# Three tile pairs of the second block's input projection by seven products, with their sums on GpSimd

## The chip, the cores and the metric

One core of a Trainium2 chip runs the whole program. The metric is the device time of one execution in microseconds (us). TensorE multiplies, VectorE, ScalarE and GpSimd do the elementwise work, SyncE issues the loads of weights. All data are float32.

## What is computed

Two blocks run one after the other on a sequence of 256 tokens of width 1024, each with two layers. The change touches only the start of the second block's layers, the mixer's input projection:

```python
h = rmsnorm(x, attn_norm_w[l])
proj = h @ w_in[l]
(z, xbc, dt_raw, sc_b, sc_c, sc_h, q, k_c, v_c, k_s, v_s, k_w, v_w, g_nsa) = jnp.split(proj, split_at, axis=-1)
y_ssd = ssd_mixer(z, xbc, dt_raw, ...)
y_sc = sc_b * causal_dwconv(sc_c * sc_h, sc_conv_w[l])
y_nsa = nsa_mixer(q, k_c, v_c, k_s, v_s, k_w, v_w, g_nsa, cos, sin, ...)
x = x + jnp.concatenate([y_ssd, y_sc, y_nsa], axis=-1) @ w_out[l]
```

nsa_mixer rotates q and the keys (apply_rope_2), compresses the rotated keys and the values in windows, and takes scores of q against the selected keys (k_s) and the window keys (k_w). The projection has 1024 rows of weights and is cut into tiles of 128 output columns: sc 6 tiles, xbc 8, z 4, q 2, keys 2 (one holds k_c and v_c, one k_s and k_w), and 148 columns that are computed with tokens in the partitions.

## The kernel before

**Tiles.** Activations stand transposed: hT is 128 partitions by 8 chunks of 256 tokens. A tile of 128 output columns is eight matmuls of 128x256 (function `up`, L699), each of which the profile shows as two instructions, into one PSUM bank. The matmuls of tokens are L708, of scores L1410, of the compression L1426. All functions record the line of the helper, so `tt` is always L2114, `stt` L2117 and `ts` L2110 or L2111.

**Seven products.** In the first block and in both FFNs, pairs of tiles are computed by Strassen's scheme in Winograd's form. hT is cut in four blocks (two halves of the chunks, two halves of the tokens), the weights of two tiles also in four; four sums of weights and four of hT are made, and seven products of four matmuls of 128x128 take the place of eight products. There VectorE makes the weight sums (`make_sums`) and GpSimd or VectorE the others. Those matmuls are L995 and L1073.

**Weights.** SyncE loads slots of 1 MB in 128 partitions into a ring of four. Slot k is issued when slot k - 4 has been used (`Loader.slot`); the ring is thus four slots ahead of TensorE. The order is written out by hand: SLOTS2A, the tokens (TOK2), SLOTS2B, two slots of the compression, SLOTS2C, SLOTS2Z.

**Banks.** `Banks` is a queue of PSUM banks. `free(kind, releaser)` takes the oldest and makes TensorE wait until it was read, by the count of the semaphore of whoever reads it: dve_released or act_released. The queue has four banks while the first four sc tiles run (banks 4 and 5 hold the norm's sums and factors), and `banks.widen()` puts banks 4 to 7 at its head where hT is complete (`h_known`), before at the key tile. With eight banks, the order of use before is: 4, 5 for the keys, 6, 7 for the queries, the four others for two xbc tiles and the tokens, 4 and 5 for sc tiles 4 and 5, then two banks for each of the four groups of scores (128 and 256 columns wide, selected keys and window keys), beginning with 6 and 7.

**Order of the mixer before, by engine.**
TensorE (`mixer2`, L1364 on): sc 0 to 3 from xg, with the steps of the norm between (`norm_step`: row sums at L727, which go to VectorE and GpSimd, then the factors spread at L741, which wait for rstd_done); keys, queries, xbc 0 and 1, tokens, sc 4 and 5; scores; compression; xbc 2 to 7 with small work between; z.
VectorE: factors (`row_factors`, in the first layer `two_factors`), hT (`normed`), then each tile as it comes: xbc with four taps of a convolution, sc by a product, keys and queries by `rotated`, which needs the turned halves from ScalarE. Then the token tiles (L2895) and small sums of them, the windows of the compression (cmpX), sc 4 and 5, eight score tiles, maxima (`less_max`), the convolution of sc, the rest of xbc.
ScalarE: `exchange` turns the halves of each rotated tile into one of two buffers (L1667, L1668), waiting for turned_used from the third on. Then it doubles the keys (L1948 to L1953), takes the sigmoid of the gates, the softplus and an exponential of small tiles (L1648, L1721 to L1725, L1634), each behind a load of its table, and the exponentials of the first scores; then it copies the compressed tile (cmpG), which TensorE waits for ahead of the fold (L1432).
GpSimd: `power` (L1997) for the norms, one operation each. It has no other work in the mixer.

```python
            for l in range(DEPTH):
                power(rstd[:, :], ms[:, :], 2)
                power(rstd[:, :], ms[:, :], 2)
                if l:
                    power(rstd[:, :], ms[:, :], 2)
                ffn2_s(l)
```

## Time and profile before

| | |
|---|---|
| median of 3 runs | 2174.43 us (2174.03 to 2174.46) |
| profiled execution, own time | 2174.26 us |
| its span | 2172.2 us |
| instructions | 42320 |
| mean granted TensorE clock | 0.999 |
| busy: TensorE, its weight loads | 2164.0, 2065.3 us |
| busy: VectorE, ScalarE, GpSimd | 1436.5, 579.1, 249.6 us |

Matmuls are pipelined: the duration of one (0.38 us for 128x256) is longer than the distance between two, so speed is read from starts of rows. Idle time of an engine matters only where TensorE waits for it. "PEld" is TensorE's loading of weights, "SPq" SyncE's issues. The first layer of the second block's mixer runs from about 1488 to 1609 us, the second from 1825 on.

### The profile page before, as it was taken

To read this page: it belongs to the slowest core of one execution; us is meant where nothing else is said; L and a number is where in the kernel's file an instruction comes from. 1 tells how busy PE (TensorE), PEld (TensorE's weight loads), DVE (VectorE), ACT (ScalarE), POOL (GpSimd) and SP (SyncE) were. 2 spreads that over 40 slices of the span, in tenths; PEclk is the share of its full clock that TensorE was granted. 3 is DMA by queue.
4 is the path that set the end of the run, shared out by engine and by line. 5 is a ranking of instruction groups with operands and counts; after the bars stand their busy time and mean duration, and the time that the engine had idled before them with its cause. 6 is when DMAs were issued, how large, how long until landed. Compare 5 with 4: busy or idle time off the path is not lost.

```text
span 2172.2 us, 42320 instructions
## 1 busy us (share of the span) xinstructions
PE 2164.0 (100%) x16996; PEld 2065.3 (95%) x16996; DVE 1436.5 (66%) x3073; ACT 579.1 (27%) x1568; POOL 249.6 (11%) x426
## 2 busy tenths in 40 slices
PE   9999999999999999999999999999999999999998
PEld 8999998889999999999988999999889999889998
DVE  6774856686766566568476766664758774658775
ACT  2210233412121022004432222201425520434530
POOL 1110000000111011100000001100004430003440
PEclk9999999999999999999999999999999999999999
DMA  9556654443655566466543546555636646636653
GB/s 255 164 164 180 164 139 125 129 146 118 188 163 160 173 170 170 161 171 164 153 107 119 172 125 169 165 176 143 172 105 175 175 156 167 175 98 178 165 163 108
DMA packets 571596, 340.29 MB, mean 157 GB/s; under 512 B 45332, under 2 KB 567432, under 8 KB 571400
## 3 DMA queue, kind: packets, MB, share of 16 engines
q1 hardware_dynamic: 566736, 335.46, 54.8%
q8 instruction: 134, 2.20, 0.4%
q10 hardware_dynamic: 4392, 1.08, 0.2%
q0 software_dynamic: 272, 1.05, 0.1%
q14 instruction: 62, 0.51, 0.1%
HBM read 336.49 MB, written 1.05 MB: 155 GB/s over the span
## 4 chain that ended last, share of the span: by engine, by line
PE 90%; issue 6%; POOLq 2%; POOL 1%; DVE 0%; DVEq 0%; ACT 0%; ACTq 0%
PE bank L995 39%; PE bank L699 16%; PE bank L1073 16%; PE bank L767 4%; PE bank L708 3%; PE bank L1268 2%; PE bank L1235 1%; PE bank L1228 1%; POOLq L2070 1%; POOL arena L2072 1%; PE bank L1395 1%; PE bank L1120 1%; PE bank L870 1%; POOLq L2088 1%; PE bank L1237 0%
## 5 line engine op out<-in xcount | busy, mean ns | idle before, releaser
L995 PE MATMUL bank<-work,arena 128*128 128x128 f32 x3000 | 375.8, 275 | 0.0
L995 PEld LDWEIGHTS bank<-work,arena 128*128 128x128 f32 x3000 | 355.1, 192 | 0.0
L2114 DVE TENSOR_TENSOR arena<-ring 128x512 f32<-128x512 f32 (+1 forms) x410 | 281.8, 728 | 97.2 <-PE bank L1073 72.1
L995 PE MATMUL bank<-hT,ring 128*128 128x128 f32 x2352 | 310.7, 275 | 0.0
L995 PEld LDWEIGHTS bank<-hT,ring 128*128 128x128 f32 x2352 | 286.6, 192 | 0.8 <-DVE work L2114 0.2
L699 PE MATMUL bank<-hT,ring 128*128 128x256 f32 x1056 | 232.9, 380 | 0.0
L699 PEld LDWEIGHTS bank<-hT,ring 128*128 128x128 f32 x1056 | 199.1, 190 | 29.3 <-issue 2.4
L1073 PE MATMUL bank<-gates,arena 128*128 128x128 f32 x1584 | 216.1, 275 | 0.0
L1073 PEld LDWEIGHTS bank<-gates,arena 128*128 128x128 f32 x1584 | 196.2, 192 | 0.0
L995 PE MATMUL bank<-work,ring 128*128 128x128 f32 x1240 | 163.1, 275 | 0.0
L1606 ACT ACTIVATE hT<-xT 128x512 f32<-128x512 f32 x48 | 30.1, 629 | 467.1 <-DVE xT L2117 441.3
L2114 DVE TENSOR_TENSOR arena<-arena,ring 128x512 f32<-128x512 f32 (+1 forms) x205 | 141.7, 691 | 15.7 <-issue 0.4
L699 PE MATMUL bank<-xg,ring 128*128 128x256 f32 x672 | 150.7, 380 | 0.0
L995 PEld LDWEIGHTS bank<-work,ring 128*128 128x128 f32 x1240 | 150.6, 192 | 0.0
L2114 DVE TENSOR_TENSOR arena<-ring,arena 128x512 f32<-128x512 f32 (+1 forms) x205 | 140.0, 683 | 15.2
L699 PEld LDWEIGHTS bank<-xg,ring 128*128 128x128 f32 x672 | 125.4, 190 | 16.6 <-DVE xg L2110 0.8
L1073 PE MATMUL bank<-work,ring 128*128 128x128 f32 x1056 | 138.5, 275 | 0.0
L995 PE MATMUL bank<-hT,arena 128*128 128x128 f32 x1000 | 132.1, 275 | 0.0
L1073 PEld LDWEIGHTS bank<-work,ring 128*128 128x128 f32 x1056 | 128.0, 192 | 0.0
L995 PEld LDWEIGHTS bank<-hT,arena 128*128 128x128 f32 x1000 | 121.7, 192 | 0.0
L1997 POOL TENSOR_TENSOR small<-small 128x2 f32<-128x2 f32 x17 | 13.7, 809 | 891.4 <-DVE small L2111 686.5
L1753 ACT ACTIVATE topw<-bank 128x128 f32<-128x128 f32 x160 | 44.4, 277 | 194.2 <-PE bank L995 194.2
(378 smaller groups left out, 3112.2 us busy)
## 6 DMA issues: line engine op xcount, KB each, us to landing
ring<-in_ffn_w_gu SPq DMA_DIRECT2D x174, 512.0 KB, 5.2
ring<-in_w_in SPq DMA_DIRECT2D x126, 512.0 KB, 5.1
ring<-in_ffn_w_down SPq DMA_DIRECT2D x112, 512.0 KB, 4.5
ring<-in_ffn_w_up SPq DMA_DIRECT2D x84, 512.0 KB, 5.3
ring<-in_w_out SPq DMA_DIRECT2D x16, 1024.0 KB, 5.0
ring<-in_ca_w_kv SPq DMA_DIRECT2D x8, 1024.0 KB, 5.1
ring<-in_ffn_w_down SPq DMA_DIRECT2D x24, 256.0 KB, 2.9
ring<-in_w_in SPq DMA_DIRECT2D x20, 256.0 KB, 4.2
```

The costliest lines, as they stand in the source:

```text
L699: mm = pe.matmul(b[0:width, 0:S], view[:, c, a:a + width], src[:, c, :], start=(k == 0), stop=(k == C - 1))
L708: mm = pe.matmul(b[:, 0:width], src[:, c, t * P:(t + 1) * P], view[:, c, 0:width], start=(c == 0), stop=(c == C - 1))
L767: return pe.matmul(acc(m), view[0:r, k % 2, m * P:(m + 1) * P], self.src[0:r, self.order[k], :], start=(k == 0 and m % 2 == 0), stop=(k == ...
L870: mm = pe.transpose(b[:, a:a + P], p[:, t, h, k * P:(k + 1) * P], ident)
L995: mm = pe.matmul(out_, a[:, c, :], b_[:, c, :], start=(start and c == 0), stop=(c == 3), skip_group_check=True)
L1073: mm = pe.matmul(bank[4 * half + where_][:, S * part + P * m:S * part + P * (m + 1)], stat[name][:, k, P * m:P * (m + 1)], moving, start=( ...
L1120: mm = pe.matmul(b[p0:p0 + HD, S - w:S], v, pt[:, a:a + w], start=(k == 0), stop=(k == len(parts) - 1), skip_group_check=True)
L1228: mm = pe.matmul(b[:, 0:S], w[:, k, :], oT[:, k, :], start=(k == 0), stop=(k == 2))
L1268: mm = pe.matmul(out_, a[:, c, :], b_[:, c, :], start=(snap == 0 and c == 0), stop=(c == 3), skip_group_check=True)
L1606: ins = act.activation(hT[:, 2 * k:2 * k + 2, :], xT[:, 2 * k:2 * k + 2, :], ACT.Square)
L1753: act.activation(keep[:, k, :], src, ACT.Copy).then_inc(sem["snapped"], 1)
L2114: return v.tensor_tensor(out_, a, b, op)
```

## The change

The keys' tile pair, the queries' pair and the last sc pair (4 and 5) are computed by seven products (`pair_of`), each into two banks, x_ (four products of 128 columns) and y_ (three). GpSimd makes the four sums of hT into Th (`pair_turned`), the four sums of each pair's weights (`pair_sums`) into memN, xg and memN again, and adds the products up (`pair_adds`). ScalarE copies both banks to SBUF (`pair_copied`), and so releases them. VectorE then rotates the copies; xbc 0 and 1 come ahead of the keys, and the banks are widened there. On ScalarE the copies of the third pair come behind the exponential of anegs. On GpSimd the first pair's sums of the second layer stand ahead of the power of that layer's norm.

The core of the diff:

```diff
+        pair_aside = [ca(3, P) for _ in range(3)]
+        pair_places = [v_[:, :, :].rearrange("p (k two) s -> p k (two s)", two=2) for v_ in (memN, xg, memN)]
+        pair_kept = [yT[:, 0:2, :], yT[:, 2:4, :], scm[:, 4:6, :]]
-        SLOTS2A = [S2[0:2], S2[2:4], [KV2, KW2], Q2, X2[0:2]]
-        SLOTS2B = [S2[4:6]]
+        SLOTS2A = [S2[0:2], S2[2:4], X2[0:2]]
+        SLOTS2B = [[KV2, KW2], Q2, S2[4:6]]
...
                 for tiles in SLOTS2A:
                     ld.cols(io["w_in_2"], l, tile_parts(tiles), ("proj_done", len(tiles)))
+                for tiles in SLOTS2B[0:2]:
+                    ld.cols(io["w_in_2"], l, tile_parts(tiles), ("pair_done", 1))
                 ld.cols(io["w_in_2"], l, tok_parts(TOK2), ("proj_done", T))
-                for tiles in SLOTS2B:
-                    ld.cols(io["w_in_2"], l, tile_parts(tiles), ("proj_done", len(tiles)))
+                ld.cols(io["w_in_2"], l, tile_parts(SLOTS2B[2]), ("pair_done", 1))
...
-                            if name == "kv":
+                            if name == "xbc" and i == 0:
                                 h_known()
                                 banks.widen()
...
+                def pair_of(k):
+                    b11, b12, b21, b22 = hT[:, 0:4, 0:P], hT[:, 0:4, P:S], hT[:, 4:8, 0:P], hT[:, 4:8, P:S]
+                    t1, t2, t3, t4 = (Th[:, i, :, :] for i in range(4))
+                    slots.next(len(tile_parts(SLOTS2B[k])))
+                    pair_slots.append((slots.r, slots.loaded))
+                    a11, a12, a21, a22 = blocks_up(slots.r)
+                    s1, s2, s3, s4 = sums_of(0, P, 4, [pair_places[k]])
+                    x_, y_ = (free("pair", "act_released") for _ in range(2))
+                    if k == 0:
+                        pe.wait_ge(sem["pair_turned"], n("pair_turned"))
+                    pe.wait_ge(sem["pair_sums"], n("pair_sums"))
+                    for out_, a, b_ in ((x_[:, 0:P], a12, b21), (x_[:, P:S], s2, t2), (x_[:, S:S + P], a22, t4),
+                                        (x_[:, S + P:2 * S], s1, t1), (y_[:, 0:P], a11, b11), (y_[:, P:S], s3, t3),
+                                        (y_[:, S:S + P], s4, b22)):
+                        for c in range(4):
+                            mm = pe.matmul(out_, a[:, c, :], b_[:, c, :], start=(c == 0), stop=(c == 3))
+                    mm.then_inc(sem["pair_done"], 1)
+
                 tiles_of(SLOTS2A)
+                pair_of(0)
+                pair_of(1)
                 tokens(len(TOK2), 148, hT)
-                tiles_of(SLOTS2B)
-                pe.wait_ge(sem["dve_released"], banks.released() - 2)
+                pair_of(2)
+                pe.wait_ge(sem["queries_turned"], n("queries_turned", 2))
                 pe.wait_ge(sem["keys_doubled"], n("keys_doubled"))
...
+            def pair_copied(k):
+                act.wait_ge(sem["pair_done"], n("pair_done"))
+                x_, y_ = (seen("act", "pair") for _ in range(2))
+                act.activation(pair_kept[k].rearrange("p a b -> p (a b)"), x_[:, :], ACT.Copy)\
+                   .then_inc(sem["act_released"], 1)
+                act.activation(pair_aside[k].rearrange("p a b -> p (a b)"), y_[:, 0:3 * P], ACT.Copy)\
+                   .then_inc(sem["act_released"], 1)
+                act.drain().then_inc(sem["pair_copied"], 1)
...
             for l in range(DEPTH):
-                turn_halves(itertools.chain(*SLOTS2A), ROPED2, xr2)
+                not_read(6)
+                pair_copied(0)
+                pair_copied(1)
+                for k in range(2):
+                    act.wait_ge(sem["pair_added"], 3 * l + k + 1)
+                    for j, (name, _, _) in enumerate(SLOTS2B[k]):
+                        exchange(pair_kept[k][:, j, :], ROPED2[name], xr2)
                 act.wait_ge(sem["keys_turned"], n("keys_turned"))
...
                 sigmoids((g12[:, :, :], 1.0))
                 softplus(lf3[:, :, :], lf3[:, :, :])
                 exps(anegs[:, :])
+                pair_copied(2)
                 exps_less_max(nsc, 0, 2 * NSA_H, P)
...
+            def pair_turned(l):
+                pool.wait_ge(sem["h_ready"], 2 * (l + 1))
...
+                pool.tensor_tensor(t1, b12, b11, ALU.subtract)
+                pool.tensor_tensor(t3, b22, b12, ALU.subtract)
+                pool.drain()
+                pool.tensor_tensor(t2, b22, t1, ALU.subtract)
+                pool.drain()
+                pool.tensor_tensor(t4, b21, t2, ALU.subtract).then_inc(sem["pair_turned"], 1)
+
+            def pair_sums(l, k):
+                r, loaded = pair_slots[3 * l + k]
+                if k == 0 and l:
+                    pool.wait_ge(sem["pair_done"], 3 * l)
+                if k == 1:
+                    pool.wait_ge(sem["early_read"], l + 1)
+                if k == 2:
+                    pool.wait_ge(sem["pair_done"], 3 * l + 1)
+                pool.wait_ge(sem[loaded[0]], loaded[1])
...
+                pool.tensor_tensor(s1, a21, a22, ALU.add)
+                pool.tensor_tensor(s3, a11, a21, ALU.subtract)
+                pool.drain()
+                pool.tensor_tensor(s2, s1, a11, ALU.subtract)
+                pool.drain()
+                pool.tensor_tensor(s4, a12, s2, ALU.subtract).then_inc(sem["pair_sums"], 1)
+
+            def pair_adds(k):
+                g = pair_kept[k].rearrange("p a (b s) -> p (a b) s", s=P)
+                p1, p7, p3 = (pair_aside[k][:, i, :] for i in range(3))
+                pool.wait_ge(sem["pair_copied"], n("pair_copied"))
+                pool.tensor_tensor(p3, p3, g[:, 3, :], ALU.add)
+                pool.tensor_tensor(g[:, 0:2, :], g[:, 0:2, :], p1.unsqueeze(1).to_broadcast([P, 2, P]), ALU.add)
+                pool.drain()
+                pool.tensor_tensor(p7, p7, g[:, 1, :], ALU.add)
+                pool.drain()
+                pool.tensor_tensor(g[:, 2:4, :], g[:, 2:4, :], p7.unsqueeze(1).to_broadcast([P, 2, P]), ALU.add)
+                pool.tensor_tensor(g[:, 1, :], g[:, 1, :], p3, ALU.add)
+                pool.drain().then_inc(sem["pair_added"], 1)
+
             for l in range(DEPTH):
+                pair_sums(l, 0)
+                if l:
+                    power(rstd[:, :], ms[:, :], 2)
+                pair_turned(l)
+                pair_sums(l, 1)
+                pair_sums(l, 2)
+                for k in range(3):
+                    pair_adds(k)
                 power(rstd[:, :], ms[:, :], 2)
                 power(rstd[:, :], ms[:, :], 2)
-                if l:
-                    power(rstd[:, :], ms[:, :], 2)
                 ffn2_s(l)
...
+                for k in range(2):
+                    for j, (name, i, _) in enumerate(SLOTS2B[k]):
+                        place(name, i, pair_kept[k][:, j, :])
                 v.wait_ge(sem["kv_doubled"], n("kv_doubled"))
...
-                tiles_of(SLOTS2B)
...
+                v.wait_ge(sem["pair_added"], 3 * l + 3)
+                tt(scm[:, 4:6, :], scm[:, 4:6, :], scm[:, 2:4, :], ALU.mult)
+                v.drain()
```

In VectorE's queue the loop over `place` stands behind the token copies and the small sums of them, and the last three lines behind `less_max` of the first scores. `rotated` now reads the copies, and each query tile signals queries_turned.

## Rows read from the trace of the kernel before

**Rows 1.** The page's part 1: busy time, share of the span, instructions.
```profile
PE 2164.0 (100%) x16996; PEld 2065.3 (95%) x16996; DVE 1436.5 (66%) x3073; ACT 579.1 (27%) x1568; POOL 249.6 (11%) x426
```

**Rows 2.** Timeline, first layer of the mixer: start, duration, engine, line, operands, count.
```profile
1499.60 2.36 DVE L2114 TENSOR_TENSOR hT<-xg,rbc 128x1024 f32<-128x1024 f32 x2
...
1503.75 20.88 PE L699 MATMUL bank<-hT,ring 128*128 128x256 f32 x96
1524.47 4.19 PE L708 MATMUL bank<-ring,hT 128*128 128x148 f32 x32
1528.50 7.07 PE L699 MATMUL bank<-hT,ring 128*128 128x256 f32 x32
1535.50 2.89 PE L1410 MATMUL bank<-arena 64*128 64x128 f32 x32
```

**Rows 3.** Timeline, TensorE, seven products of the first block's last FFN.
```profile
1482.73 1.95 PE L1073 MATMUL bank<-gates,arena 128*128 128x128 f32 x16
1484.52 1.06 PE L1073 MATMUL bank<-gates,ring 128*128 128x128 f32 x8
```

**Rows 4.** Single lines on GpSimd: ns min/median/max, first and last start.
```profile
L2033 POOL TENSOR_TENSOR work<-work x2: 1262/1265/1268, 425.4 to 1164.1; 128x512 f32<-128x512 f32 x2
...
L2038 POOL TENSOR_TENSOR work<-work x2: 1262/1266/1269, 429.5 to 1168.2; 128x512 f32<-128x512 f32 x2
...
L2069 POOL TENSOR_TENSOR arena<-arena x42: 721/726/1017, 1631.4 to 2095.3; 128x255 f32<-128x255 f32 x42
```

**Rows 5.** Timeline and slot landings, second layer's norm (1820 to 1840).
```profile
1825.64 22.42 SPq L501 DMA_DIRECT2D ring<-in_w_in  x10
...
1831.44 0.70 POOL L1997 TENSOR_TENSOR small<-small 128x2 f32<-128x2 f32 x1 [59.99 <-DVE small L2111]
...
1832.84 0.38 PE L741 MATMUL bank<-consts,small 128*128 128x128 f32 x2
...
DMA to landing us min/median/max: 4.0/5.3/6.0
```

**Rows 6.** Timeline, VectorE, first layer: key tile, second token tile, cmpX, maxima.
```profile
1508.26 0.43 DVE L2870 COPY arena<-bank 64x256 f32<-64x256 f32 x1 [0.72 <-ACT arena L1668]
...
1509.55 0.42 DVE L2114 TENSOR_TENSOR arena<-a 64x256 f32<-64x256 f32 x1
...
1528.70 0.31 DVE L2895 COPY arena<-bank 128x148 f32<-128x148 f32 x1 [1.59 <-PE bank L708]
...
1529.94 1.15 DVE L2114 TENSOR_TENSOR arena<-arena,vecs 128x120 f32<-128x120 f32 x4
...
1540.82 1.22 DVE L2585 TENSOR_REDUCE small<-work 128x8 f32<-128x1024 f32 x1
```

**Rows 7.** Timeline, ScalarE, first layer; last, its copies of banks (ns min/median/max).
```profile
1517.77 0.37 ACT L1667 ACTIVATE arena<-bank 32x256 f32<-32x256 f32 x1 [1.92 <-PE bank L699]
...
1519.32 0.41 ACT L1948 ACTIVATE arena<-arena 64x256 f32<-64x256 f32 x1
...
1521.90 1.28 ACT L1648 ACT_TABLE_LOAD   x1
1529.57 0.22 ACT L1648 ACTIVATE small<-small 128x24 f32<-128x24 f32 x1 [6.39 <-DVEq L2901]
...
1534.49 0.21 ACT L1634 ACTIVATE small<-small 128x8 f32<-128x8 f32 x1
...
L1731 ACT ACTIVATE work<-bank x46: 485/513/618, 393.0 to 1927.3; 128x384 f32<-128x384 f32 x38, 128x512 f32<-128x512 f32 x8
```

**Rows 8.** Timeline, TensorE's first row; below, windows at the end (PEclk third from last).
```profile
1.22 4.63 PE L1522 MATMUL bank<-b 128*128 128x256 f32 x10 [1.22 <-DVEq L3079]
...
2165.00:2166.00 1.00, 0.71 (x7) 0.47 (x5) 0.21 (x1) 0.21 (x1) 0.70 (x1) 1.00 0.00 0
...
2167.00:2168.00 1.00, 0.00 (x0) 0.00 (x0) 0.20 (x1) 0.69 (x1) 0.00 (x0) 0.64 0.16 50
```

More of the change, by code:

```diff
@@ L339, in build @@
                "gate_sigmoid",
+               "pair_turned", "pair_sums", "pair_done", "pair_copied", "pair_added", "queries_turned", "early_read",
                "gate_ready",
@@ L471, in staged @@
             return b4[:, 2 * j + q % 2, :]
-        sum_slots = []
+        sum_slots, pair_slots = [], []
         def tail_of(slots):
@@ L1954, in _ @@
                 ins.then_inc(sem["kv_doubled"], 1)
-                not_read(T + 2 + 6)
+                not_read(T + 6)
                 sigmoids((g12[:, :, :], 1.0))
@@ L2094, in ffn2_s @@
                 n("snapped", 5 * (len(ORDER2) - EARLY2))
-            for l in range(DEPTH):
+            def pair_turned(l):
+                pool.wait_ge(sem["h_ready"], 2 * (l + 1))
+                b11, b12, b21, b22 = hT[:, 0:4, 0:P], hT[:, 0:4, P:S], hT[:, 4:8, 0:P], hT[:, 4:8, P:S]
+                t1, t2, t3, t4 = (Th[:, i, :, :] for i in range(4))
+                pool.tensor_tensor(t1, b12, b11, ALU.subtract)
[4 more added lines that the diff above has]
+                pool.tensor_tensor(t4, b21, t2, ALU.subtract).then_inc(sem["pair_turned"], 1)
@@ new lines, in pair_sums @@
+            def pair_sums(l, k):
[7 more added lines that the diff above has]
+                pool.wait_ge(sem[loaded[0]], loaded[1])
+                a11, a12, a21, a22 = blocks_up(r)
+                s1, s2, s3, s4 = sums_of(0, P, 4, [pair_places[k]])
+                pool.tensor_tensor(s1, a21, a22, ALU.add)
[4 more added lines that the diff above has]
+                pool.tensor_tensor(s4, a12, s2, ALU.subtract).then_inc(sem["pair_sums"], 1)
@@ L2864, in place @@
                         ins = tt(scm[:, i, :], b[:, 0:S], rbc[:, :], ALU.mult)
-                    elif name == "sc":
-                        ins = tt(scm[:, i, :], b[:, 0:S], scm[:, i - 2, :], ALU.mult)
                     else:
@@ L2870, in place @@
                             v.tensor_copy(kvT[HD:P, 0, :], b[HD:P, 0:S])
-                            rotated(b, HD, 1, xr2, [(kvT[0:HD, 0, :], 0, HD)])
+                            rotated(b, HD, 1, xr2, [(kvT[0:HD, 0, :], 0, HD)], False)
                         elif name == "kw":
-                            rotated(b, P, 1, xr2, [(ksT[0:HD, 0, :], 0, HD), (kwT[HD:P, 0, :], HD, P)])\
+                            rotated(b, P, 1, xr2, [(ksT[0:HD, 0, :], 0, HD), (kwT[HD:P, 0, :], HD, P)], False)\
                                 .then_inc(sem["keys_turned"], 1)
                         else:
-                            rotated(b, P, 1, xr2, [(nqT[:, i, :], 0, P)])
+                            rotated(b, P, 1, xr2, [(nqT[:, i, :], 0, P)], False).then_inc(sem["queries_turned"], 1)
                         v.drain()
@@ L2887, in mixer2 @@
                 tiles_of(SLOTS2A[0:2])
+                v.drain().then_inc(sem["early_read"], 1)
                 if l == 0:
@@ L2891, in mixer2 @@
                     v.drain()
-                tiles_of(SLOTS2A[2:])
+                tiles_of(SLOTS2A[2:3])
                 for t in range(T):
@@ L3052, in mixer2 @@
                     .then_inc(sem["operand_ready"], 1)
-                v.wait_ge(sem["act_released"], n("act_released", 1 + 4))
+                v.wait_ge(sem["act_released"], n("act_released", 1 + 6 + 4))
                 v.drain()
```

## Prediction

> **What bounds the kernel now.** The page's busy table comes first: TensorE is busy for the whole span [rows 1], so a microsecond of matmul that goes is a microsecond of time, and so is every wait that is put into its queue. Then TensorE's timeline through the part that changes, the second block's mixer, first layer [rows 2]. The reader is to see that each row starts where the one before ends: 96 instructions of 128x256 (keys, queries, the first two xbc tiles), 32 of tokens, 32 for the last two sc tiles, then the scores at 1535.50. Nobody else is late there. I also read the other engines' timelines in that stretch, because the change moves ScalarE and GpSimd work into the path that feeds the scores.
>
> **Change, part by part.**
>
> *TensorE's own saving.* 96 instructions take 1524.47 - 1503.75 = 20.72 us, 0.216 each [rows 2]; a pair of tiles is 32 of them, 6.91 us. A seven-product pair is 28 matmuls of 128 columns, 56 instructions. In the FFN such instructions run 16 in 1484.52 - 1482.73 = 1.79 us, 0.112 each [rows 3]: 6.27 us. Three pairs in two layers save 6 x 0.64 = 3.8 us. The largest gain this change can have is that 3.8.
>
> *GpSimd's sums, first layer.* A chain of four 128x512 operations takes from 425.4 to 429.5 + 1.27, so 5.37 us [rows 4]. The first pair's sums run 1497.2 to 1502.6 (behind the two powers of the norm), those of hT to 1508.0 (hT is ready at 1501.96 [rows 2]), the second pair's to 1513.4. TensorE needs them at 1503.75 + 6.91 = 1510.66 (after the xbc tiles) and at 1516.93: hidden, by 2.7 and 3.5 us. The third pair's sums wait for pair one's products (they share memN) and run 1516.9 to 1522.3; needed at 1527.2: hidden by 4.9.
>
> *GpSimd's sums, second layer.* Here pair_sums(1, 0) stands ahead of the power that TensorE waits for in the norm, and it waits for weights. That slot is the fourth of the ring, issued only when the last down products are done, at 1825.64, and a slot lands 5.3 us later (4.0 to 6.0) [rows 5]; three issues instead of two add a little. So sums from 1831.1 to 1836.5, then the power of 0.70: 1837.2. Before, the power ended at 1832.14 and TensorE spread the factors at 1832.84 without waiting [rows 5]. TensorE stops for 1837.5 - 1832.8 = 4.7 us. Bounds: 3.4 with the earliest landing, 5.4 with the latest. I take 4.7.
>
> *The path to the scores.* With the saving, TensorE ends pair one at 1516.93, pair two at 1523.20, tokens (4.03 us [rows 2]) at 1527.2, pair three at 1533.5; before, it was there at 1535.4. The adds of pair one start after the third sums, at 1522.3: five operations of 128 or 256 columns, at most 0.73 each [rows 4], some 3.3 us, so 1525.6; pair two's end at 1528.9. VectorE now takes the token copies first: they end 0.5 us after the second token product [rows 6], and the small work to the point where the four cmpX operations used to begin (1529.94) shifts with them, to 1528.5. Then it rotates: keys 1.7 us (1508.26 to 1509.97), the second key tile 1.7 (no copy of 0.43, but two adds), each query tile 1.3 (neither) [rows 6]. Keys are rotated by 1530.2 and 1531.9, queries by 1533.2 and 1534.4. ScalarE's turned halves have two buffers, so the fourth exchange (four activations, 1.54 us [rows 7]) waits for the second key tile's second product at 1531.0 and ends at 1532.6, and the six doubling copies (2.6 us [rows 7]) end at 1535.1. The first scores therefore start at 1534.4 instead of 1533.5: a wait of 0.9.
>
> *The added wait that decides.* The scores take all eight banks in turn. The ones the last group (128 rows, 256 columns, kwT) needs are 4 and 5, used last by the third pair, and these are now released by ScalarE's copies, not by VectorE. In ScalarE's queue pair_copied(2) stands behind the sigmoid, the softplus and the exponential of the small tiles, with their table loads. Before, these ran while TensorE worked on the sc tiles: a load of 1.28 at 1521.90 ahead of them, then 1529.57 to 1534.70, 5.13 us [rows 7]. After, they start when the doubling is done: 1535.1 + 1.28 + 5.13 = 1541.5, then two copies of 0.62 and 0.51 [rows 7]: 1542.7, seen by TensorE at about 1542.9. The group's start before was 1535.50 + two thirds of 2.82 = 1537.4. TensorE is 5.5 us late in each layer, saving included; all that is queued behind (compression, xbc tiles) goes with it. The 0.9 above is inside this wait. Bounds: if GpSimd's chain is 2 us slower the turn of the halves is later by 1.4, giving 6.9; if ScalarE could come to the copies at once, 0.9 - 1.9 = -1.0, which its program order excludes.
>
> *Behind it.* The third pair's adds end at 1542.7 + 3.3 = 1546.0; VectorE wants them after its maxima, which move from 1542 [rows 6] by some 5 to 1547: nothing. VectorE loses two products of 0.42 and gains one of 0.7. The DMAs are as many as before in the same four slots, pairs released once, not per tile: nothing.
>
> *The clock.* Each score wait leaves TensorE idle for about 5.5 + 1 = 6.5 us. The trace has both levels, though the start's granted clock reads full: the first ten 128x256 instructions take 4.63 us, 0.46 each, the lower level (1.2 GHz) [rows 8], against 0.216 [rows 2] at the 2.4 GHz level. At the end the granted clock is 0.64 of full in 2167 to 2168, after the last matmul ended at 2165.7 [rows 8]. So I expect the clock to fall in a wait of 6.5 us and to come back as at the start, after some 4.6 us of work at half speed, which costs half of that: 2.3 us, twice. Bounds: 0 and 2.8 each. For the 4.7 us wait in the norm I take 0. The Trainium skill (TensorE: Matmul & The Clock Gate, Part 1, What's actually happening) says that the lower clock is the default state and that activity releases it. By that rule also the norm's wait may be paid for, a rival below.
>
> **Sum.** 5.5 + 5.5 (scores, two layers) + 4.7 (norm) + 4.6 (clock) = 20.3 on the profiled execution's own 2174.26 (span 2172.2): 2194.6. That execution stands 0.2 below the median of the runs, so the same holds against 2174.43.
>
> **Rivals.** *B, the waits without the clock.* The waits are right, but the engine keeps its clock: 2174.3 + 15.7 = 2190.0. For it: in the whole span before, the clock falls only after the last matmul. Chance 0.27.
>
> *C, GpSimd slows down where VectorE is busy.* One add of 255 columns took 1.017 instead of 0.726 [rows 4], 1.4 times. If all its chains go so, the second layer's sums take 7.5 (2.1 more) and each score path up to 1.4 more, with the clock lost in the norm as well: about 2199. Against it: of 42 such adds the median is at the minimum. The Trainium skill (GPSIMD Engine Reference, Specifications) says that its SBUF interfaces are shared with VectorE, with contention when VectorE reads two SBUF inputs, and Engine selection advises VectorE for elementwise work. The rows' 1.27 for 128x512 already hold what sharing there was in the first block. Chance 0.13.
>
> *D, the saving survives: not slower.* The copies of the third pair come before TensorE needs banks 4 and 5 (by about 1536), and the second layer's weights and sums are done by 1832. Then only the 3.8 is left: 2170.5. It decides at one place, ScalarE's queue between the doubling and pair_copied(2); the table loads stand against it. Chance 0.06, half on either side of 0.2%.
>
> *E, the change does only part of what I read.* The score wait is short (the bank order is another than I traced) but the norm's wait stays, and the compressed tile's copy, which comes after ScalarE's exponentials, is late by about 2.5 in each layer: 2174.3 + 5 + 4.7 = 2184. Chance 0.08.
>
> **How the numbers follow.** Forecast 0.46. The range 2186 to 2200 holds B, the forecast and most of C, and leaves out D and E. A measurement of this kernel tells about 0.2% (4.3 us) from no change. Faster: half of D, 0.03. Same: the rest of it and a little, 0.04. Slower: all else, 0.93.
>
> **What would show it.** Right: in TensorE's waits, some 6 us in each layer ahead of the last eight score matmuls, released by an ACT copy of 128x384; a wait of about 4.7 for the POOL power ahead of the factors in the second layer; a granted clock under 1.0 in the slices behind the score waits; the pair's rows 0.112 apart; table loads on ACT after the doubling copies. Wrong: no gap at the scores, or the power of the second layer at 1832 as before, or a gap at pair one (then hT's sums are what is late).

## The result, and the profile after

The changed kernel takes 2199.68 us (median of 4 runs, 2199.17 to 2199.99) against 2174.44 (4 runs, 2174.03 to 2174.73): slower by 25.2 us, ratio 1.0117, 95% interval 1.0105 to 1.0129. Its profiled execution took 2199.63 us, with a span of 2197.5, 25.3 above before's 2172.2, and a mean granted clock of 0.993 instead of 0.999. Line numbers are 5 higher on TensorE up to the norm (`up` is L704, the tokens L713, the norm's row sums and factors L732 and L746) and 25 higher in the mixer: the scores are L1435, the compression L1451, the fold L1457. The pairs' products are L1422.

The page's part 1, to be read against [rows 1]:

```profile
PE 2167.4 (99%) x17140; PEld 2070.4 (94%) x17140; DVE 1448.3 (66%) x3071; ACT 585.2 (27%) x1580; POOL 307.5 (14%) x488
```

TensorE's busy time grew by 3.4 us although 3.8 us of products went, so the products that are left ran 7.2 us slower in sum; the other 21.9 of the 25.3 is idle time that was not there. TensorE's waits name it (what waited, on what; us in total, times, longest). Before, the list held only the start's 1.2 and one 0.2:

```profile
PE bank L1435 <- ACT arena L1662: 12.5, 2, 6.3
PE bank L746 <- POOL small L2039: 6.0, 1, 6.0
PE bank L1435 <- DVE arena L2207: 3.5, 2, 1.8
PE bank L1547 <- DVEq L3176: 1.2, 1, 1.2
```

Both layers wait twice at the scores, the second layer also at the norm. TensorE's timeline, first layer, against [rows 2]:

```profile
1503.98 7.14 PE L704 MATMUL bank<-hT,ring 128*128 128x256 f32 x32 [0.16 <-DVE hT L2207]
1510.96 1.05 PE L1422 MATMUL bank<-hT,ring 128*128 128x128 f32 x8
...
1517.21 1.06 PE L1422 MATMUL bank<-hT,ring 128*128 128x128 f32 x8
...
1523.47 4.19 PE L713 MATMUL bank<-ring,hT 128*128 128x148 f32 x32
...
1535.67 2.03 PE L1435 MATMUL bank<-arena 64*128 64x128 f32 x24 [1.76 <-DVE arena L2207]
1543.95 2.08 PE L1435 MATMUL bank<-arena 64*128 64x256 f32 x8 [6.25 <-ACT arena L1662]
1545.96 2.69 PE L1451 MATMUL bank<-ring,arena 128*32 128x128 f32 x64
...
1555.59 0.30 PE L1457 MATMUL bank<-consts,e 128*128 128x32 f32 x2
```

A pair takes 1517.21 - 1510.96 = 6.25 us, as forecast, and no pair waits for GpSimd: the saving is real. It is gone at 1543.95, where the last eight score products start. The compression behind them took 2.62 us (1545.96 to 1548.58) where it took 1.88 before (1538.32 to 1540.20):

```profile
1538.32 1.96 PE L1426 MATMUL bank<-ring,arena 128*32 128x128 f32 x64
```

The engine runs slower behind the wait. The windows show that (granted clock third from last):

```profile
1541.00:1543.00 2.00, 0.00 (x0) 0.00 (x0) 0.00 (x0) 1.96 (x5) 0.00 (x0) 0.50 0.00 0
1543.00:1548.00 5.00, 4.05 (x56) 3.19 (x60) 1.82 (x7) 0.81 (x2) 2.73 (x5) 0.55 0.01 3
1548.00:1551.00 3.00, 3.00 (x35) 2.54 (x28) 2.76 (x7) 1.43 (x7) 0.00 (x0) 1.00 0.66 175
...
1845.00:1847.00 2.00, 0.00 (x0) 0.00 (x0) 0.00 (x0) 0.00 (x0) 1.86 (x3) 0.50 0.80 194
1847.00:1852.00 5.00, 4.54 (x14) 3.74 (x15) 3.45 (x5) 0.00 (x0) 1.28 (x2) 0.57 0.00 0
...
1894.00:1902.00 8.00, 5.62 (x73) 4.29 (x73) 3.32 (x10) 2.23 (x5) 2.73 (x5) 0.50 0.06 8
```

At the end of each wait of 6 us the clock stood at 0.50, the 1.2 GHz level. By windows of 1 us it came back after some 4 us of work in the first layer's scores and behind the norm, and after some 6 us in the second layer's scores.

What TensorE waited for stands on ScalarE's timeline, against [rows 7]:

```profile
1530.66 0.42 ACT L1702 ACTIVATE arena<-arena 32x256 f32<-32x256 f32 x1 [2.26 <-DVE a L2207]
...
1536.24 0.41 ACT L1994 ACTIVATE arena<-arena 64x255 f32<-64x255 f32 x1
1536.67 1.28 ACT L1683 ACT_TABLE_LOAD   x1
...
1541.44 1.28 ACT L1669 ACT_TABLE_LOAD   x1
...
1542.85 0.58 ACT L1660 ACTIVATE arena<-bank 128x512 f32<-128x512 f32 x1
1543.33 0.48 ACT L1662 ACTIVATE arena<-bank 128x384 f32<-128x384 f32 x1
```

The eight activations of the queries' exchange begin at 1530.66, the doubling ends at 1536.65, then four table loads of 1.28 us (at 1536.67, 1538.35, 1539.91 and 1541.44) stand between small activations, and only then come the two copies that free the banks (to 1543.81).

VectorE, to be read against 2.36 us for the two products of hT before [rows 2] and 3.25 for the eight operations on xT; the first line is of the kernel before:

```profile
1504.29 3.25 DVE L2117 SCALAR_TENSOR_TENSOR xT<-xT,gains,topw 128x256 f32<-128x256 f32 x8
...
1499.50 4.33 DVE L2207 TENSOR_TENSOR hT<-xg,rbc 128x1024 f32<-128x1024 f32 x2
1503.76 1.40 DVE L2207 TENSOR_TENSOR arena<-bank,rbc 128x256 f32<-128x256 f32 x4
1505.31 10.24 DVE L2210 SCALAR_TENSOR_TENSOR xT<-xT,gains,topw 128x256 f32<-128x256 f32 x8
```

GpSimd in the second layer's norm, against [rows 5]:

```profile
1841.46 1.26 POOL L2162 TENSOR_TENSOR memN<-ring 128x512 f32<-128x512 f32 x1 [61.55 <-DMA ring<-in_w_in]
...
1846.71 0.70 POOL L2039 TENSOR_TENSOR small<-small 128x2 f32<-128x2 f32 x1
```

And TensorE's rows of the second layer:

```profile
1847.46 0.69 PE L746 MATMUL bank<-consts,small 128*128 128x128 f32 x2 [6.01 <-POOL small L2039]
1847.94 8.73 PE L704 MATMUL bank<-xg,ring 128*128 128x256 f32 x32
...
1896.38 2.08 PE L1435 MATMUL bank<-arena 64*128 64x256 f32 x8 [6.26 <-ACT arena L1662]
1898.38 3.64 PE L1451 MATMUL bank<-ring,arena 128*32 128x128 f32 x64
```

The 32 products behind the norm took 8.73 us where they took 7.07 before, the clock again:

```profile
1833.06 7.07 PE L699 MATMUL bank<-xg,ring 128*128 128x256 f32 x32
```

### The profile page after: what moved, and what is told of

The parts are those of the page before. It is cut to its first block, busy times and chain, and to the rows that moved or that the text cites. A ratio compares the mean times of both kernels' runs of the same rounds, so it can differ in the third digit from the quotient of the medians.

```text
span 2197.5 us, 42719 instructions
## 1 busy us (share of the span) xinstructions
PE 2167.4 (99%) x17140; PEld 2070.4 (94%) x17140; DVE 1448.3 (66%) x3071; ACT 585.2 (27%) x1580; POOL 307.5 (14%) x488
## 3 DMA queue, kind: packets, MB, share of 16 engines
q10 hardware_dynamic: 4392, 1.08, 0.2%
## 4 chain that ended last, share of the span: by engine, by line
PE 87%; issue 6%; POOLq 2%; POOL 1%; ACT 1%; DVE 1%; DMA 1%; ACTq 0%; DVEq 0%; SPq 0%
PE bank L1000 39%; PE bank L1078 16%; PE bank L704 14%; PE bank L772 4%; PE bank L713 3%; PE bank L1273 2%; PE bank L1240 1%; PE bank L1422 1%; PE bank L1233 1%; POOLq L2112 1%; POOL arena L2114 1%; PE bank L1400 1%; PE bank L1125 1%; PE bank L875 1%; POOLq L2130 1%
## 5 line engine op out<-in xcount | busy, mean ns | idle before, releaser
L1000 PEld LDWEIGHTS bank<-hT,ring 128*128 128x128 f32 x2352 | 286.5, 192 | 0.9 <-DVE work L2207 0.4
L704 PE MATMUL bank<-hT,ring 128*128 128x256 f32 x864 | 191.4, 381 | 0.2 <-DVE hT L2207 0.2
L704 PEld LDWEIGHTS bank<-hT,ring 128*128 128x128 f32 x864 | 162.9, 190 | 25.2 <-issue 3.1
L704 PE MATMUL bank<-xg,ring 128*128 128x256 f32 x672 | 152.4, 383 | 0.0
L704 PEld LDWEIGHTS bank<-xg,ring 128*128 128x128 f32 x672 | 126.6, 192 | 17.2 <-DVE xg L2203 0.8
L2062 POOL TENSOR_TENSOR gates<-work 128x128 f32<-128x128 f32 x66 | 34.2, 518 | 459.8 <-DVE work L2207 459.8
```

The costliest lines, as they stand in the source:

```text
L704: mm = pe.matmul(b[0:width, 0:S], view[:, c, a:a + width], src[:, c, :], start=(k == 0), stop=(k == C - 1))
L1000: mm = pe.matmul(out_, a[:, c, :], b_[:, c, :], start=(start and c == 0), stop=(c == 3), skip_group_check=True)
L2062: pool.tensor_tensor(t1, b12, b11, ALU.subtract)
```

## The experiments

There are twelve runs of eleven kernels (two_pairs was run in two jobs). Medians of before in the same jobs were 2174.0 to 2174.2. Names in the diffs are those of the program; each kernel starts from the changed one, but for sums_alone, which starts from the kernel before.

### The norm's wait: power_first

```diff
-                pair_sums(l, 0)
                 power(...)
+                pair_sums(l, 0)
```

> The changed kernel (2199.7 us), with GpSimd's power for the second layer's norm ahead of the first pair's weight sums. Theory: TensorE's wait of 6.0 us ahead of the factors (L746) is GpSimd's queue: the power stands behind four sums that wait for a slot. Moved, the wait goes to 0 and so does the lower clock behind it (8.73 against 7.07 for 32 matmuls of 128x256, and 0.3 in the factors): 6.2 + 1.9 = 8.1 less, 2191.6 us. The sums then end at about 1847 and hT's at 1852, ahead of need (1855). Rival 1: the wait was not what lowered the clock: 2193.5. Rival 2: the sums are now late for the pair, and a wait of some us shows ahead of L1422: 2195 or more.

Measured: 2191.67 us (2191.26 to 2192.83), ratio 1.0081 (1.0066 to 1.0096). The wait at the factors is gone, the 32 products behind them take 7.07 us, the scores wait as before. 8.0 us less: the wait's 6.0 and 1.9 of clock behind it. One line's place on GpSimd was a third of the loss.

### The clock behind it: norm_wait_filled

Ahead of the wait in the second layer, TensorE multiplies constants into bank 7, which is free there; nothing reads these products.

```diff
+                        if fill[0]:
+                            keep_busy(12)
```

> The changed kernel, with 12 matmuls of 128x256 (constants, into a bank that nobody reads) put ahead of TensorE's wait for the factors in the second layer. They take 24 x 0.216 = 5.2 us, less than the wait of 6.0, so the wait's own length stays. Theory: the engine's idleness is what lowered the clock, and the lower clock cost 1.9 us: the 32 matmuls behind the wait take 7.07 instead of 8.73, 2197.8 us. Rival 1: the slow matmuls behind the wait have another cause: 2199.7. Rival 2: the filling ends late and costs more than it gives: above 2200.

Measured: 2197.43 us (2196.53 to 2198.53), ratio 1.0107 (1.0092 to 1.0122). TensorE's timeline of this kernel:

```profile
1840.97 5.34 PE L1550 MATMUL bank<-consts 128*128 128x256 f32 x24
1847.48 0.43 PE L748 MATMUL bank<-consts,small 128*128 128x128 f32 x2 [1.17 <-POOL small L2044]
1847.75 7.07 PE L704 MATMUL bank<-xg,ring 128*128 128x256 f32 x32
```

From the factors to hT's first product it is 1854.66 - 1847.48 = 7.2 us, where the changed kernel takes 1856.52 - 1847.46 = 9.1. The granted clock of this kernel reads 1.00 from 1838 to 1850. The clock's cost behind the norm's wait is thus measured by itself, and it was not in my sum.

### The banks behind ScalarE's tables: copies_first

```diff
+                pair_copied(2)
                 (sigmoids, softplus, exponential of anegs)
-                pair_copied(2)
```

> The changed kernel, with ScalarE's two copies of the third pair ahead of the sigmoid, softplus and exponential with their four table loads. Theory: the 6.3 us wait in the scores is for banks 4 and 5. Now the copies end at about 1537.8, the last score group starts by 1538, and the clock stays up. But the exponentials of the first scores and the copy of the compressed tile (L1457 waits for it) are still behind the tables: that copy comes at about 1549.7, TensorE is there at 1547.6, so a new wait of about 2.2 us in each layer, and 0.6 further on. TensorE at L1457 5.8 us earlier in the first layer and 6.8 in the second, less 1.2: 2188.3 us. Rival: the banks are not what is waited for, but the pair's own chain (copies, adds, turns): the wait stays above 4 us and the time at 2197 or more.

Measured: 2189.90 us (2188.36 to 2190.92), ratio 1.0072 (1.0057 to 1.0087). TensorE's waits of this kernel:

```profile
PE bank L746 <- POOL small L2039: 6.1, 1, 6.1
PE bank L1435 <- DVE arena L2207: 3.5, 2, 1.7
PE bank L1457 <- ACTq L2004: 3.3, 2, 1.7
```

The wait for ScalarE's copy is gone, so it was the order in ScalarE's queue that held the banks. What was hidden behind it comes to light: the fold now waits 1.7 for the copy of the compressed tile, which also stands behind the tables. The clock fell even there; the 32 products behind the first layer's fold took 8.84 us instead of 7.15:

```profile
1549.82 0.41 PE L1457 MATMUL bank<-consts,e 128*128 128x32 f32 x2 [1.66 <-ACTq L2004]
...
1551.39 8.84 PE L704 MATMUL bank<-hT,ring 128*128 128x256 f32 x32
```

### Both: power_and_copies

> Both edits. Theory: the two add, since they are two places in TensorE's queue with a gap between them: 2199.7 - 8.1 - 11.4 = 2180.2 us. Left are the waits for the turned queries (1.7 in each layer), about 2.2 ahead of L1457 in each layer, VectorE's slower work beside GpSimd. Rival: the clock's loss in the second layer's scores depends on the norm's wait before it, and the sum is off by a microsecond or more either way.

Measured: 2181.62 us (2180.22 to 2183.11), ratio 1.0034 (1.0022 to 1.0047). The two causes are separate: the gains of the two kernels above, 8.0 and 9.8, sum to 17.8, and together they give 18.1. What is left, 7.5 us over before, are the queries' wait (3.5) and the fold's (3.3) with the clock behind them (behind the second layer's fold 32 products took 10.12 us instead of 7.15 in the profiled execution), and the later hT, less the saving.

### VectorE beside GpSimd: sums_alone

The kernel before, and on GpSimd twelve operations of 128x512 on constants into a place that nothing uses then, where the change has its sums in the first layer.

> The kernel before, with twelve GpSimd operations of 128x512 on constants, whose results nobody reads, put at the start of the second block's first layer, where the changed kernel has its sums (about 1496.6 to 1513). Theory: GpSimd's sums take VectorE's second read of SBUF, so VectorE's two-input work slows down beside them: the making of hT from 2.36 to about 4.3 us and the eight products on xT from 3.25 to about 10, GpSimd's own operations staying near 1.27; TensorE loses some 0.5 to 0.7 us waiting for hT, so 2174.8 us, and nothing else. Rival: VectorE was slow in the changed kernel for another reason (other data, the weights' loads): the rows stay at 2.4 and 3.3, and the time at 2174.1.

Measured: 2174.81 us (2174.16 to 2175.29, 10 runs), ratio 1.0003 (0.9994 to 1.0012). Its VectorE timeline:

```profile
1499.43 4.34 DVE L2126 TENSOR_TENSOR hT<-xg,rbc 128x1024 f32<-128x1024 f32 x2
...
1505.02 10.25 DVE L2129 SCALAR_TENSOR_TENSOR xT<-xT,gains,topw 128x256 f32<-128x256 f32 x8
```

These are the changed kernel's durations to 0.01 us, with nothing of the change but work on GpSimd. Of GpSimd's twelve operations meanwhile, eight took 1.26 or 1.27 us, as in [rows 4], two took 1.38 and 1.45, and the two beside the products of hT 2.06 and 2.07. So it is mostly VectorE that loses, by 1.8 times for the products of hT and 3.2 times for the operations on xT. Those eight take 1.28 us each, about the length of one GpSimd operation. What VectorE reads from a bank did not slow down: the four products of 128x256 between the two rows took 1.40 us, against 1.08 for three and 0.42 for one before. TensorE's first product with hT came 16.34 us after the mixer's first product instead of 15.66, 0.7 later; 0.3 of that was lost ahead of the norm's factors. The Trainium skill (GPSIMD Engine Reference, Specifications) says the SBUF interfaces are shared with VectorE; this shows which engine paid here.

### The compressed tile's copy first: copied_tile_first

power_and_copies, with the copy of the compressed tile ahead of the exponentials of the first scores.

```diff
-                exps_less_max(nsc, 0, 2 * NSA_H, P)
                 (copy of the compressed tile)
+                exps_less_max(nsc, 0, 2 * NSA_H, P)
```

> As power_and_copies, and on ScalarE the copy of the compressed tile ahead of the eight exponentials of the first scores. Theory: the 1.65 us wait ahead of L1457 in each layer goes, the time falls by 3.3 us, and by what the clock loses around it in the second layer (up to 1): 2178 us. Rival: VectorE's chain to the hidden tile (L1464), already late by 0.5 in one layer, takes the wait over and only half is won: 2180.

Measured: 2181.97 us (2181.61 to 2184.61), ratio 1.0040 (1.0024 to 1.0055), a miss: nothing was gained. The fold's wait is gone, but the next thing is late. Its waits:

```profile
PE bank L1464 <- DVE arena L2207: 4.8, 2, 2.4
PE bank L1435 <- DVE arena L2207: 3.5, 2, 1.8
```

L1464 is the first product with the hidden tile, which VectorE makes behind its convolution of sc tiles 4 and 5. VectorE comes to it late. Part of that is its own queue: it takes up the scores at 1538.28 instead of 1536.24, behind the rotations, and a product of 0.68 us on the third pair's tiles now stands ahead of the convolution. Part is ScalarE: its table loads now stand behind the turned queries and the third pair's copies, and VectorE waits for what comes out of them, as it did not before:

```profile
1542.69 0.17 DVE L2210 SCALAR_TENSOR_TENSOR small<-small 128x16 f32<-128x16 f32 x1 [0.60 <-ACT small L1760]
1544.21 0.24 DVE L2210 SCALAR_TENSOR_TENSOR small<-small 128x8 f32<-128x8 f32 x2 [1.34 <-ACT small L1669]
```

### The queries' wait: three_pairs

copied_tile_first, with pair one's adds ahead of the third sums on GpSimd, and the keys rotated ahead of the tokens on VectorE.

> All of copied_tile_first, and GpSimd adds the first pair up ahead of the third pair's sums, and VectorE rotates the keys ahead of the token copies. Theory: the wait for the turned queries is set by GpSimd's second adds (about 1530.2) and two exchanges, and falls from 1.75 to about 0.9 in each layer. The saving of 3.8 us then stands against 1.8 of waits and 0.7 to 1.5 of slower VectorE: 2173.5 us, no difference to before that can be told. Rival: the queries' chain is as late as before, since ScalarE's second exchange was not held by VectorE: 2175.5.

Measured: 2183.89 us (2181.95 to 2184.40), ratio 1.0044 (1.0031 to 1.0056), a miss in the other direction. Its ScalarE timeline shows why the queries are no earlier:

```profile
1524.38 0.60 ACT L1660 ACTIVATE arena<-bank 128x512 f32<-128x512 f32 x1 [5.28 <-PE bank L1422]
...
1531.44 0.41 ACT L1702 ACTIVATE arena<-arena 32x256 f32<-32x256 f32 x1 [3.35 <-POOLq L2181]
```

ScalarE's first exchange still waits behind the copies of pair two, and the queries' exchange waits for GpSimd's second adds, which now stand behind the third sums. The keys' rotation fell beside those sums: a pair of products of 64x256 took 1.99 us where it took 0.75. The waits stayed at 1.7 and 2.4.

### The third pair undone: two_pairs

copied_tile_first with sc tiles 4 and 5 by `tiles_of` as before, and the keys rotated ahead of the tokens.

```diff
-        SLOTS2B = [[KV2, KW2], Q2, S2[4:6]]
+        SLOTS2B = [[KV2, KW2], Q2]
+        SLOTS2S = [S2[4:6]]
...
-                pair_of(2)
+                tiles_of(SLOTS2S)
```

> Keys and queries in pairs by seven products, the last sc tiles as before the change (VectorE reads their banks), the power first, the compressed tile's copy first, keys rotated ahead of the token copies. Theory: without the third pair GpSimd is free for the adds, the queries are turned by 1532.6 while TensorE is at sc 5 until 1534, and no wait is left at the scores; the saving is 4 x 0.64 = 2.6 us less 0.7 for the later hT: 2172.2 us, faster than before by 0.1%. Rival: the later hT and the slower VectorE cost as much as the two pairs save, or a new wait shows in the chain behind the scores: 2174 or more.

Measured: 2172.75 us (2172.51 to 2173.44, 11 runs), ratio 0.9994 (0.9985 to 1.0003). Its waits are the start's, as before, and 0.2 twice at hT:

```profile
PE bank L1549 <- DVEq L3175: 1.2, 1, 1.2
...
```

### The same again: two_pairs_again

> The kernel of two_pairs unchanged, to see on the same chip as three_lean whether its 2172.75 us repeats. Theory: 2172.8, a ratio of 0.999 to before. Rival: it was the chip's share, and the ratio is 1.000 or above.

Measured: 2172.81 us (2172.46 to 2173.50, 11 runs), ratio 0.9994 (0.9985 to 1.0003). Two jobs agree on 1.3 to 1.5 us less than before, where two pairs in two layers save 4 x 0.64 = 2.6 and the later hT takes 0.7. Part of the rest is at the scores, where 32 instructions took 3.22 and 3.23 us instead of 2.82, with no wait long enough to be listed; what they hang on was not followed. Each interval still holds 1: the medians are 0.06% lower, and that is not told from no change.

### The convolution behind the compressed keys: conv_later

copied_tile_first, with the product and the convolution of sc 4 and 5 behind VectorE's copies of the compressed keys and values.

> As copied_tile_first, with VectorE's work on sc tiles 4 and 5 (their product and the convolution, 4.6 us, which only the output product reads) moved behind the copies of the compressed keys and values. Theory: the 2.4 us wait ahead of L1464 in each layer is VectorE's queue: the hidden tile stands behind this work and behind the wait for ScalarE's exponential. Moved, both waits go, with the lower clock behind the one in the second layer (1.7): 2181.97 - 4.8 - 1.7 = 2175.5 us. Left are the two waits of 1.75 for the queries. Rival: the chain of ScalarE's tables itself makes the hidden tile late, and L1464 still waits for over 1 us; or the work moved is in the way at its new place and a wait of 2 us and more shows at L1146 or L704: 2179 or more.

Measured: 2189.21 us (2188.71 to 2190.15), ratio 1.0070 (1.0056 to 1.0083), a miss. The wait at the hidden tile is gone as said; this one came in its place:

```profile
PE bank L1146 <- DVE gates L2210: 7.6, 2, 3.8
```

L1146 spreads the sums of the decays into banks that VectorE reads just behind the convolution. The convolution, some 4 us long, made TensorE wait at both places where it stood in one piece.

### The queries' chain mended: three_lean

conv_later, and VectorE makes the third pair's sums, ScalarE copies each pair only ahead of its own exchange, GpSimd adds each pair as it comes, and VectorE rotates the keys ahead of the token copies.

> Three pairs with all that was learned: power first, third pair's copies ahead of the tables, compressed tile's copy ahead of the exponentials, sc work later, and further: VectorE makes the third pair's four sums, so that GpSimd adds pairs one and two as they come; ScalarE turns the keys ahead of copying the queries' pair; VectorE rotates the keys ahead of the token copies. Theory: GpSimd's queue and ScalarE's order are what hold the queries; the second adds end at about 1529, the queries are rotated at about 1534 when TensorE ends the third pair, and the wait at L1435 falls under 0.3: 2174.2 - 3.8 + 0.7 (hT late in the first layer) + some 0.5 = 2171.6 us, 0.1% faster than before. Rival: two exchanges, two rotations and the doubling after the second adds are too long by themselves, a wait of over 1 us stays at L1435 in each layer: 2174 or more.

Measured: 2186.29 us (2185.33 to 2186.41), ratio 1.0054 (1.0041 to 1.0068). The waits at the scores fell from 1.7 each to 0.3 and less: the queries' chain is the order of these three queues, as argued; which of the edits gave how much was not separated. The 3.8 at L1146 stayed, with the clock behind it, so the total missed.

### The convolution in two: three_split

three_lean, with one tile's convolution in the change's place, and the other behind the products with the masks.

```diff
+                (product and convolution of sc tile 4)
                 tiles_of(SLOTS2C[0:1])
...
+                (product and convolution of sc tile 5)
                 probabilities(0)
```

> Three pairs as in three_lean, with the convolution split: the first of its two tiles where the change had both (after the first scores' maxima), the second one behind the products with the masks, ahead of the first probabilities, where VectorE had about 2.7 us in hand. Theory (each of the two waits that the full convolution makes, at the hidden tile when it comes early and at the spread sums when it comes late, is its own length of some 4 us on VectorE; half of it fits in each place): no wait over 0.4 us at the hidden tile and none at the spread sums, the granted clock stays full, and what is left is the third saving of 0.6 us per layer less the later normalised states (0.7) and 0.5 us per layer at the scores: 2171.7 us, ratio 0.999. Rival (half of it is still too long, or TensorE's products with the probabilities come late by it): one wait of 1 to 2.5 us per layer at the hidden tile or at the first product with the probabilities, and the clock falls behind it in one layer: 2175 to 2180 us.

Measured: 2174.54 us (2173.80 to 2174.79, 11 runs), ratio 1.0002 (0.9993 to 1.0011). Its waits:

```profile
PE bank L1436 <- ACT arena L1663: 0.7, 2, 0.3
PE bank L1465 <- DVE arena L2204: 0.6, 2, 0.3
PE bank L732 <- DVE hT L2204: 0.5, 2, 0.3
...
```

With all three pairs every long wait is gone and the clock reads 0.999. But the time is that of before, 2.8 above my expectation. At the spread of the sums TensorE stands at 1556.20 against 1556.15 before: 1.12 ahead when the scores begin (1534.38 against 1535.50), and all of it given back up to there, 0.6 of it in the listed waits at L1436 and L1465, each 0.3 in this layer. Which of VectorE's operations each small wait hangs on was not followed.

## Why the prediction was right, and where its sum was short

The direction, the range and the mechanism held, the range by 0.3 us: 2199.7 is 5 us above the forecast. Four terms came out above their own bounds or the 0 that was taken for them: the first layer's lateness (7.0 against at most 6.9), the norm's wait (6.0 against 5.4), the second layer's clock behind the scores (3.0 against 2.8) and the clock behind the norm (1.9 against 0). That the range still held their sum is partly luck, and the number alone lies nearer to rival C's 2199 than to the forecast; it is the waits and their releasers that speak for the mechanism. By its steps:

| step | forecast | measured |
|---|---|---|
| a pair on TensorE | 6.27 | 6.25 |
| GpSimd's sums, first layer | hidden | hidden |
| late at the last score group, layer 1, layer 2 | 5.5, 5.5 | 7.0, 6.2 |
| norm's wait, second layer | 4.7 | 6.0 (6.2 with the factors) |
| clock behind the scores | 2.3, 2.3 | 1.8, 3.0 |
| clock behind the norm | 0 | 1.9 |
| sum | 20.3 | 26.1 |

Lateness is against the start of that group before, each on its layer's own base: 1543.95 less 1537.38 (the forecast's 1535.50 + two thirds of 2.82) less the mixer's 0.45 (it began at 1487.64 instead of 1488.09), and in the second layer 1896.38 less 1873.59 (found the same way) less the 16.56 by which hT's products were already late (1856.52 instead of 1839.96). The sum takes 6.2 for the norm, since the factors came 13.57 us after that layer's first product instead of 7.39. From 26.1 that 0.45 goes off, and about 0.35 that is spread over the rest, to the span's 25.3.

**The saving** was right to 0.02 us a pair.

**The deciding wait** was where I put it, released by the copy of 128x384, and copies_first shows the cause. Its size in the first layer was short by 1.5. ScalarE's last exchange ended at 1534.07, not at 1532.15 (my 1532.6 on the earlier base), 1.9 late, and two steps failed there. Some 1.5 of it is VectorE: I moved its work with its old durations, and it began to rotate at 1529.51 instead of 1528.05. hT came 0.7 late beside GpSimd (sums_alone), and the stretch from the second token copy to the first rotation took 1.81 instead of 1.24 beside GpSimd's adds. The other 0.5 or so is the exchange: I had only the fourth wait for a free buffer, but with two buffers the third waits as well, until VectorE has multiplied the first key (1530.57), and then eight activations follow in a row. On my own times that gives 1528.5 + 1.06 + 3.5 = 1533.1 instead of 1532.6. No run separates the two; the split is worked out from the rows. From the doubling on, my 5.13 + 1.28 and the copies' lengths held: 7.16 measured, 7.6 forecast. The separate wait of 0.9 for the queries was 1.7, by the same two steps. In the second layer, whose late hT is taken off above, the wait was short by 0.7.

**The norm's wait** was short by 1.3, because of the landing. I took the sums to start 5.5 us after the slot's first issue; they started 1841.46 - 1834.09 = 7.4 after it. The slot comes in one transfer of 512 KB and two of 256 KB, issued at 1834.09, 1834.50 and 1835.12 and landed 4.0, 4.8 and 6.2 us later. Even the slot of two before was complete only 5.7 us after its first issue (second transfer issued at 1826.05, landed 5.3 later). "Three issues instead of two add a little" was the term: 1.9 us, less 0.6 elsewhere in the sum. Whether the third issue or the narrower pieces (64 columns) made it late, no run separates. My upper bound (5.4) came from the landings of slots of two and did not hold.

**The clock** was right in kind at the scores, 4.6 forecast and 4.8 measured, though unevenly. Taking 0 for the norm's wait was the wrong choice, and its 1.9 is shown by norm_wait_filled. The rival of a clock lost there too, named beside the forecast, was right.

**Rivals.** B (no clock loss) falls by the windows. C's 2199 comes near the result by another road: it had the clock lost in the norm, which came true, and the slowing beside the other engine, but put that on GpSimd, whose operations mostly kept 1.27 (the slowed ones took 1.45 to 2.06); VectorE paid. D (the saving survives) needed both orders changed: only after power, copies, the compressed tile's copy, sums and convolution were all moved did three pairs come back to before. E's part about the compressed tile's copy was right as what is late next (1.7 a layer in copies_first), but hidden behind the bank wait.

## What to carry to other kernels

When a step hands its PSUM banks to another engine's queue, look at what stands ahead of the release in that queue: here four table loads held two banks, and one moved line gave 9.8 us back, and another, the power put ahead of sums that wait for weights, 8.0. Work moved to GpSimd is not free where VectorE reads two SBUF inputs beside it. A wait of TensorE can cost more than its length, since the clock may fall behind it (1.8 to 3.0 us on top of each wait of 6 here). And when one wait is removed the next late engine shows, so add up all of them (here VectorE's 4 us convolution) before counting the saving.

## What was not expected of the hardware

VectorE beside GpSimd: two products of 128x1024 went from 2.36 to 4.33 us, eight operations on xT from 3.25 to 10.24, and sums_alone gave 4.34 and 10.25 without the rest of the change; GpSimd's 128x512 stayed mostly at 1.27 us, with single ones up to 2.07.

The clock also fell behind waits much shorter than 6 us: behind 1.66 at the fold in copies_first (32 products in 8.84 us instead of 7.15), and behind 2.42 at the hidden tile of three_pairs, where the window after it shows

```profile
1560.00:1562.00 2.00, 2.00 (x11) 1.23 (x11) 1.66 (x5) 0.28 (x1) 0.00 (x0) 0.50 0.83 338
```

while it stayed at 1.00 behind the 1.17 left in norm_wait_filled and behind the same 2.42 in the first layer of copied_tile_first; in that kernel's second layer it read 0.73 on average over 1898 to 1902, the 4 us behind that wait. The Trainium skill (TensorE: Matmul & The Clock Gate, Part 1, What's actually happening) calls the lower clock the default that activity releases; the rows agree with that much, and do not say why one wait of this size loses it and another doesn't.
